# Six low parts of a narrow expert block on GpSimd, three pieces split at a block's end, the seating chain moved

## The diff under test

Narrow blocks: the low part of one piece of the up projection in each of the units 0 to 5 (pieces 3, 7, 13, 19, 25 and 31 of the 42) is subtracted by GpSimd with the same instruction, and TensorE waits for it on a semaphore of its own. All blocks: both splitting engines make pieces 0, 1 and 2 of the next block ahead of the last hidden unit's split, and pieces 3 and 4 behind the gathered tokens. Router: between the selections of the two token tiles one low part is made in place of three; the softmax's tail and the whole seating chain are a function called in the first block, at the start of unit 1; ScalarE waits for `routed` and TensorE for `fold_ready` only behind the first block. The router's small tiles get an earlier place in memory, where they are not overwritten.

```diff
+EARLY = 3
+POOLED = tuple(expert_pieces(j)[1] + 1 for j in range(EU - 1))
+LOW_AT = {False: tuple(range(EP)), True: tuple(q for q in range(EP) if q not in POOLED)}
...
 GpSimd
+        with pool.Fori(0, PAIRS) as i:
+            for q in POOLED:
+                pool.wait_ge(hi_ready, count((i, 2, 2), EP, FRONT + q + 1))
+                nc.gpsimd.tensor_tensor(low[q % RING][:], ring[q % RING][:],
+                                        w_hi[:, (FRONT + q) % SPLITS, :].bitcast(F32), ALU.subtract).then_inc(pool_low, 1)
...
 ScalarE, expert_block
             expert_his(b, at, EP)
+            if follows is not None:
+                expert_his(later(b), 0, EARLY)
             hidden_hi(b, EU - 1, narrow)
             if follows is not None:
                 gathered_hi(later(b), follows == "narrow")
-                expert_his(later(b), 0, AHEAD)
+                expert_his(later(b), EARLY, AHEAD)
...
-        act.wait_ge(routed, 1)
         gathered_hi((None, 0, 0), False)
         no_outputs()
         expert_block((None, 0, 0), False, "wide")
+        act.wait_ge(routed, 1)
...
 VectorE, router
             if a == 0:
-                expert_los((None, 0, 0), 2, AHEAD)
+                expert_los((None, 0, 0), 2, 3)
         nc.vector.tensor_tensor(diff[:], top_v[:, :, 1], top_v[:, :, 0], ALU.subtract).then_inc(diff_ready, 1)
...
         dve.wait_ge(rank_done, 1)
...
             nc.vector.tensor_scalar(pick[:, a, :], iota_s[:], slot_e[:, a, 0:1], None, ALU.is_equal).then_inc(pick_ready, 1)
...
         then(nc.vector.tensor_copy(count_e[:], bank[4][:, TT * NE:(TT + 1) * NE]))
+        expert_los((None, 0, 0), 3, 4)
+        def place_experts():
+            (the gates, fold, the ranks, order_at, count_max, slot_of, gate_of: the chain as it was)
...
 VectorE, expert_block
+                if first and j == 1:
+                    place_experts()
                 if j:
-                    expert_los(b, at, min(g + 2 + AHEAD, EP))
+                    expert_los(b, at, min(g + 2 + AHEAD, EP), narrow)
...
-            expert_los(b, at, EP)
+            expert_los(b, at, EP, narrow)
+            if follows is not None:
+                expert_los(later(b), 0, EARLY, follows == "narrow")
             hidden_lo(b, EU - 1, narrow)
             if follows is not None:
                 gathered_lo(later(b), follows == "narrow")
-                expert_los(later(b), 0, AHEAD)
+                expert_los(later(b), EARLY, AHEAD, follows == "narrow")
...
         gathered_lo((None, 0, 0), False)
+        expert_los((None, 0, 0), 4, AHEAD)
...
 TensorE, expert_in
-            pe.wait_ge(lo_ready, count(b, EP, s + 1))
+            if narrow and q in POOLED:
+                pe.wait_ge(pool_low, count((b[0], 1, 0), len(POOLED), POOLED.index(q) + 1))
+            else:
+                pe.wait_ge(lo_ready, low_count(b, narrow, q))
...
+        expert_block((None, 0, 0), (None, 0, 0), False, "wide")
         pe.wait_ge(fold_ready, 2)
-        expert_block((None, 0, 0), (None, 0, 0), False, "wide")
```

More of the change, by code:

```diff
@@ L120, in build @@
     g0_.close()
+    t_ = ExitStack()
+    logits = sb("logits", [P, TT, NE], F32, t_)
+    top_v = sb("top_v", [P, TT, 8], F32, t_)
+    top_i = sb("top_i", [P, TT, 8], U32, t_)
+    top_f = sb("top_f", [P, TT, 2], F32, t_)
+    diff = sb("diff", [P, TT], F32, t_)
+    p2 = sb("p2", [P, TT], F32, t_)
+    psum_g = sb("psum_g", [P, TT], F32, t_)
+    g1 = sb("g1", [P, TT], F32, t_)
+    g2 = sb("g2", [P, TT], F32, t_)
+    oh = sb("oh", [P, TT, 2, NE], F32, t_)
+    sel = sb("sel", [P, TT, NE], F32, t_)
+    gate_e = sb("gate_e", [P, TT, NE], F32, t_)
+    slot_e = sb("slot_e", [P, TT, NE], F32, t_)
+    count_e = sb("count_e", [P, NE], F32, t_)
+    key_e = sb("key_e", [P, NE], F32, t_)
+    rank_e = sb("rank_e", [P, NE], F32, t_)
+    seat = sb("seat", [P, NE, NE], F32, t_)
+    seat_x = sb("seat_x", [P, TT, NE, NE], F32, t_)
+    count_at = sb("count_at", [P, NE], F32, t_)
+    order_f = sb("order_f", [P, NE], F32, t_)
+    t_.close()
     fold_in = sb("fold_in", [P, 2, N], F32R)
@@ L228, in build @@
     gT_lo = sb("gT_lo", [P, KT, P], F32R)
[L229 to L250, removed]
     e_a = sb("e_a", [P, N])
@@ L297, in build @@
     e_added = sem("e_added")
+    pool_low = sem("pool_low")
     halves_in, halves_done, fold_ready = sem("halves_in"), sem("halves_done"), sem("fold_ready")
@@ L357, in count, with low_count @@
         return first * per + c if var is None else var * (step * per) + (first * per + c)
+    def low_count(b, narrow, q):
+        i = LOW_AT[narrow].index(q) + 1
+        var, step, first = b
+        if var is None:
+            return first * EP + FRONT + i - (PAIRS * len(POOLED) if first >= NE - 1 else 0)
+        if step == 2:
+            return var * (2 * EP - len(POOLED)) + (first * EP + FRONT + i - len(POOLED) * (first > 2))
+        return var * EP + (FRONT + i - PAIRS * len(POOLED))
     def later(b):
@@ L918, in expert_lo, with expert_los @@
                                     w_hi[:, (FRONT + q) % SPLITS, :].bitcast(F32), ALU.subtract).then_inc(lo_ready, 1)
-        def expert_los(b, q0, q1):
-            for q in range(q0, q1):
-                expert_lo(b, q)
+        def expert_los(b, q0, q1, narrow=False):
+            for q in LOW_AT[narrow]:
+                if q0 <= q < q1:
+                    expert_lo(b, q)
         norm(2, QKV0 - 1, QKV0)
@@ L1053, in _ @@
             nc.vector.tensor_scalar(pick[:, a, :], iota_s[:], slot_e[:, a, 0:1], None, ALU.is_equal).then_inc(pick_ready, 1)
[L1054 to L1058, removed]
@@ L1059, in _ @@
-        then(nc.vector.tensor_copy(count_e[:], bank[4][:, TT * NE:(TT + 1) * NE]))
[L1062 to L1091, removed]
+        then(nc.vector.tensor_copy(count_e[:], bank[4][:, TT * NE:(TT + 1) * NE]))
@@ new lines, in _, with seated @@
+        expert_los((None, 0, 0), 3, 4)
+        def place_experts():
+            dve.wait_ge(p2_ready, 1)
+            then(nc.vector.tensor_scalar(psum_g[:], p2[:], 1.0, None, ALU.add))
+            then(nc.vector.reciprocal(g1[:], psum_g[:]))
+            then(nc.vector.tensor_tensor(g2[:], p2[:], g1[:], ALU.mult))
+            for a in range(TT):
+                then(nc.vector.tensor_scalar(gate_e[:, a, :], oh[:, a, 0, :], g1[:, a:a + 1], None, ALU.mult))
+                then(nc.vector.scalar_tensor_tensor(out=gate_e[:, a, :], in0=oh[:, a, 1, :], scalar=g2[:, a:a + 1],
+                                                    in1=gate_e[:, a, :], op0=ALU.mult, op1=ALU.add))
+            nc.vector.tensor_copy(gate_col[:], gate_e[:, :, 0])
+            nc.vector.tensor_scalar(fold[:, HALF:P], ident[:, 0:HALF], 0.0, None, ALU.mult).then_inc(fold_ready, 1)
+            nc.vector.tensor_scalar(fold[:, 0:HALF], ident[:, HALF:P], 1.0, None, ALU.mult).then_inc(fold_ready, 1)
+            dve.wait_ge(pool_narrow, 1 + 2 * NE)
+            then(nc.vector.scalar_tensor_tensor(out=key_e[:], in0=count_e[:], scalar=float(NE), in1=expert_at[:],
+                                                op0=ALU.mult, op1=ALU.add))
+            then(nc.vector.memset(key_e[:, 0:1], float(NE * (T + 1))))
+            then(nc.vector.tensor_tensor(seat[:], key_e[:].unsqueeze(1).broadcast_to([P, NE, NE]),
+                                         key_e[:].unsqueeze(2).broadcast_to([P, NE, NE]), ALU.is_gt))
+            then(nc.vector.tensor_reduce(rank_e[:], seat[:], AX_X, ALU.add))
+            then(nc.vector.tensor_tensor(seat[:], rank_of[:].unsqueeze(2).broadcast_to([P, NE, NE]),
+                                         rank_e[:].unsqueeze(1).broadcast_to([P, NE, NE]), ALU.is_equal))
+            def seated(out_, of, a=0):
+                then(nc.vector.tensor_tensor(seat_x[:, a], seat[:], of.unsqueeze(1).broadcast_to([P, NE, NE]), ALU.mult))
+                then(nc.vector.tensor_reduce(out_, seat_x[:, a], AX_X, ALU.add))
+            seated(order_f[:], expert_at[:])
+            then(nc.vector.tensor_copy(order_at[:], order_f[:]))
+            seated(count_at[:], count_e[:])
+            then(nc.vector.tensor_tensor(count_at[:], count_at[:], more_at[:], ALU.add))
+            then(nc.vector.tensor_reduce(cmax_f[:], count_at[:], AX_X, ALU.max))
+            nc.vector.tensor_copy(count_max[:], cmax_f[:]).then_inc(routed, 1)
+            for a in range(TT):
+                seated(slot_of[:, a, 0:NE], slot_e[:, a, :], a)
+                seated(gate_of[:, a, 0:NE], gate_e[:, a, :], a)
+            then(nc.vector.tensor_copy(gate_of[:, :, NE:BLOCKS], gate_of[:, :, 0:NE]))
+            then(nc.vector.tensor_tensor(slot_of[:, :, NE:BLOCKS], slot_of[:, :, 0:NE],
+                                         more_at[:].unsqueeze(1).broadcast_to([P, TT, NE]), ALU.add))
+            then(nc.vector.tensor_scalar(slot_of[:, :, NE:BLOCKS], slot_of[:, :, NE:BLOCKS], float(P), None, ALU.subtract))
@@ L1130, in add_scattered, with expert_block @@
             nc.vector.tensor_tensor(hs, hs, dst_bank[:], ALU.add).then_inc(e_added, 1)
```

(12 more changed lines are left out.)

## What the kernel has to compute

```python
logits = xf @ router_w
top_vals, top_idx = lax.top_k(logits, 2)
gates = jax.nn.softmax(top_vals, axis=-1)
...
def expert_block(xb, e):      # wg, wu: 8 x 1024 x 3584; wd: 8 x 3584 x 1024
    return (jax.nn.silu(xb @ wg[e]) * (xb @ wu[e])) @ wd[e]
...
y = zeros.at[row_token].add(y_rows * row_gate[:, None])
return rms_norm(h + y)
```

## The kernel as it stood

| | |
|---|---|
| time, median of 3 runs | 1416.26 us (1415.01 to 1432.24) |
| the profiled execution, its own time | 1415.64 us |
| its span | 1413.9 us |
| PE busy | 1317.6 us, 93% |
| DVE busy | 1112.8 us, 79% |
| ACT busy | 883.7 us, 63% |
| POOL busy | 6.8 us, 0% |
| chain that ended last, by engine | PE 68%; DVE 16%; issue 10%; ACT 5% |
| DMA | 419.21 MB, mean 296 GB/s |

### One profiled run, no edit

How to read it: one execution, slowest core, us unless ns; L and a number is a source line. 1 busy time by engine, 2 the same in 40 slices (tenths; PEclk the granted TensorE clock), 3 DMA queues, 4 the chain that set the end, 5 groups by cost and what they waited for, 6 DMA issues and landing times.

```text
span 1413.9 us, 18066 instructions
## 1 busy us (share of the span) xinstructions
PE 1317.6 (93%) x6736; PEld 1101.9 (78%) x6740; DVE 1112.8 (79%) x952; ACT 883.7 (63%) x735; POOL 6.8 (0%) x43
## 2 busy tenths in 40 slices
PE   6999999999969999999898999988999998889995
PEld 5989999978858888788676788866778876777884
DVE  5774554466578886986999898699899869989883
ACT  4334333353346776665897766598686768877771
POOL 0010000000000000000000000000000000000000
PEclk9999999999969999999999999999999999999998
DMA  9654555543178999999899999999999999999940
GB/s 329 208 179 168 187 197 182 181 163 118 57 271 318 357 359 328 335 357 363 303 391 393 393 379 354 326 342 393 395 394 366 359 329 348 396 393 385 358 172 32
DMA packets 194224, 419.21 MB, mean 296 GB/s; under 512 B 8544, under 2 KB 40800, under 8 KB 194144
## 3 DMA queue, kind: packets, MB, share of 16 engines
q1 hardware_dynamic: 193136, 415.83, 80.9%
q10 hardware_dynamic: 1008, 2.24, 0.5%
HBM read 416.99 MB, written 1.05 MB: 296 GB/s over the span
## 4 chain that ended last, share of the span: by engine, by line
PE 68%; DVE 16%; issue 10%; ACT 5%; DVEq 0%; DMA 0%; ACTq 0%
PE bank L1225 58%; DVE low L917 11%; ACT w_hi L585 4%; PE bank L1480 2%; PE bank L1488 2%; PE bank L1528 1%; DVE low L746 1%; DVE e_a L1149 1%; PE bank L1234 1%; PE bank L1399 1%; PE bank L1420 0%; DVE xn L778 0%; DVE newton L766 0%; DVE eT_hi L1120 0%; DVE h L1130 0%
## 5 line engine op out<-in xcount | busy, mean ns | idle before, releaser
L917 DVE TENSOR_TENSOR low<-ring,w_hi 128x2048 fp32r<-128x2048 f32 x336 | 755.7, 2286 | 66.4 <-ACT w_hi L585 66.0
L585 ACT CAST w_hi<-ring 128x2048 fp32r<-128x2048 f32 x336 | 632.8, 1913 | 130.1 <-PE bank L1225 106.0
L1225 PE MATMUL bank<-w_hi,gT_hi 128*128 128x512 f32 x560 | 225.5, 403 | 7.0 <-issue 5.9
L1225 PE MATMUL bank<-w_hi,gT_lo 128*128 128x512 f32 x560 | 222.2, 397 | 0.0
L1225 PE MATMUL bank<-low,gT_hi 128*128 128x512 f32 x560 | 221.9, 396 | 0.0
L746 DVE TENSOR_TENSOR low<-ring,w_hi 128x2048 fp32r<-128x2048 f32 x56 | 126.3, 2287 | 21.7 <-ACT w_hi L503 21.5
L1225 PE MATMUL bank<-xT_hi,w_hi 128*128 128x256 f32 (+1 forms) x512 | 143.3, 280 | 0.0
L1225 PE MATMUL bank<-xT_hi,low 128*128 128x256 f32 (+1 forms) x512 | 143.1, 280 | 0.0
L1225 PE MATMUL bank<-xT_lo,w_hi 128*128 128x256 f32 (+1 forms) x512 | 143.1, 279 | 0.0
L1488 PE MATMUL bank<-w_hi,gT_hi 128*128 128x512 f32 x336 | 138.4, 412 | 0.0
L1488 PE MATMUL bank<-low,gT_hi 128*128 128x512 f32 x336 | 136.0, 405 | 0.0
(11 more groups left out here) (234 smaller groups left out, 1618.3 us busy)
## 6 DMA issues: line engine op xcount, KB each, us to landing
ring<-in_od_exp_wg SPq DMA_DIRECT2D x112, 1024.0 KB, 6.3
ring<-in_od_exp_wu SPq DMA_DIRECT2D x112, 1024.0 KB, 6.2
ring<-in_od_exp_wd SPq DMA_DIRECT2D x112, 1024.0 KB, 6.0
ring<-in_ev_ffn_wg SPq DMA_DIRECT2D x11, 1024.0 KB, 5.1
ring<-in_ev_ffn_wu SPq DMA_DIRECT2D x11, 1024.0 KB, 5.2
ring<-in_ev_ffn_wd SPq DMA_DIRECT2D x11, 1024.0 KB, 4.8
ring<-in_ev_w_in SPq DMA_DIRECT2D x10, 1024.0 KB, 10.3
ring<-in_od_w_qkv SPq DMA_DIRECT2D x5, 1024.0 KB, 5.2
```

What stands on the lines that cost most here:

```text
L585: nc.scalar.copy(w_hi[:, (FRONT + q) % SPLITS, :], ring[q % RING][:]).then_inc(hi_ready, 1)
L917: nc.vector.tensor_tensor(low[q % RING][:], ring[q % RING][:], w_hi[:, (FRONT + q) % SPLITS, :].bitcast(F32), ALU.subtract).then_inc(lo_re ...
L1225: ins = mm(dst, fixed, moving, start=start and i == 0, stop=stop and i == 2)
```

## Forecast, written ahead of the run

The prediction took wide blocks as bound by TensorE and narrow ones by VectorE, with DMA close behind. Its terms, -4 -12 -6 +14, summed to about -8 us: 1408 us, range 1374 to 1434.

## Timing with the edit

Slower: a run takes 0.97% more time than it did.

The changed kernel takes 1430.89 us, median of 20 runs, against 1416.15 us before (20 runs). The ratio is 1.0097, with a 95% interval of 1.0082 to 1.0112: it is slower by 1%. One of the 20 executions took 2608.51 us; it does not move the median.

A forecast was written before the change was run, and what follows sets the result against it.

The forecast's parts named there:

- What bounds the blocks: Expert blocks: wide ones bound by TensorE (126.7 of 128.9 us busy), narrow ones by VectorE (105.0 of 111.0), DMA close behind.
- GpSimd and VectorE exclude each other: Narrow blocks: the two engines cannot read memory at once, so GpSimd's six low parts cost +14 us in three; 6 in 10.
- the +4 to +5: Narrow block: net us added by GpSimd's six low parts if the two engines cannot read memory at once.
- The strongest slower case: Narrow blocks: each GpSimd subtraction holds VectorE for its full length and TensorE waits too, about +14 us each; 1440 us.
- The case in which the engines run side by side: Narrow blocks: with both engines running freely, each falls about 9 us more until DMA binds; near 1378 us.
- Three pieces split early at a block's end: Block ends: early low parts fill VectorE's idle 5.9 us; 4 us in each narrow block, 1 to 2 in wide ones.
- Router and seating chain: Router path 3.4 us shorter with one low part; seating chain paid from first wide block's VectorE slack; about -4 us.

## Review

### Why the prediction was wrong

The forecast was 1408 us, 1374 to 1434, slightly faster. The time, 1430.89 us, lies inside the range but on the other side of the kernel before. Of its terms:

- **What bounds the blocks: right for the second block and for narrow ones that wait for VectorE, too simple for the rest.** The second block, a wide one, stayed TensorE's (126.5 of 126.5 us). Narrow ones followed VectorE: with 110.9 us busy they took 116.8 us, with 102.2 us busy 106.9 us. With 88.9 us busy one took 97.5 us, but there TensorE was busy for longer, 93.6 us.
- **GpSimd and VectorE exclude each other: right as a mechanism, and held for likelier, but its cost was mis-sized. This is the step that failed.** It was put at +14 us and measured +31 us: the changed kernel takes 1430.89 us, and with GpSimd's six subtractions of each narrow block back on VectorE it takes 1399.81 us. This is the main cause of the slower time. Put into the kernel before by themselves, they cost 36 us (1453.34 against 1417.5). What was wrong is the overlap. Of up to 23.5 us of waiting in a narrow block (six subtractions of 3.9 us, scaled from an instruction with one input), part was to be covered by 11 us of VectorE's other work. A subtraction took 4.6 us when VectorE was idle, 27.7 us for six. In the changed kernel VectorE's mean low part was 2503 ns against 2288 over 318 of them, 68 us, or 3.8 us of blocking for each of the 18: 22.8 us in a block, so that only about 5 us were covered. Less the 13.7 us spared that is 9 us a block, 27 in three. The forecast's sum does not come out of its terms either: 23.5 less 11 less 13.7 is -1 us, without any cover it is +10, and the +4 to +5 lies between the two.
- **Where the 31 us lie.** By blocks, the three narrow ones are longer by 9.9, 11.4 and 13.1 us with GpSimd's part, 34.4 in all; what the 7 us beyond VectorE's 27 are made of was not isolated. The wide blocks behind them are shorter by 1.9, 2.8 and 0.9 us. Another 1.8 us lie ahead of the first gather, where both kernels do the same.
- **The strongest slower case, 1440 us**, was this mechanism at +14 us in each narrow block. Its direction was the one that came. The half of it in which TensorE waits for GpSimd's piece did not: in the changed kernel's trace no wait of TensorE ends with one. Its terms sum to 1436 us.
- **The case in which the engines run side by side, near 1378 us.** With GpSimd filling its six pieces with zeros and subtracting 8 columns of each, the kernel took 1378.43 us. That the numbers meet is in part luck: the forecast's other terms had gains of 4 us by the router and seating and of 6 us in the wide blocks, which hardly came, and a fill of 1.8 us is not a subtraction of 4.6.
- **Three pieces split early at a block's end: right as a sum, in part by luck.** 18 us were forecast and 16.6 measured (1416.37 without it, 1399.81 with it, neither with GpSimd's part). The narrow blocks gave 4.2, 5.8 and 5.8 us against 4 each. The wide ones, put at 1 to 2 us less each and 6 in all, gave nothing together: the second and the last block lost 1.7 and 2.6 us, but the two behind narrow blocks grew from 128.7 to 130.4 and from 128.2 to 131.3 us.
- **Router and seating chain: the router's part right, the chain's price wrong.** The forecast was -4 us, with the chain paid from VectorE's slack in the first block. The path from the last instruction ahead of the router to the first gather got 3.4 us shorter, as forecast (16.4 to 13.0 us), but router and chain alone took 1416.37 us against 1417.5, no difference that can be measured (ratio 0.9986 to 1.0005). The chain takes 7.4 us in a row on VectorE, ahead of two low parts and of the hidden unit's low part, and TensorE waited 3.1 us for that last one. The forecast counted VectorE's slack over the whole block; what counted was how early the next piece that TensorE needed stood in VectorE's order.

Signed and summed against the kernel before: about -1 for router and seating, -17 for the early split, +31 for GpSimd's part, +13. The split into terms depends on their order by some us: without GpSimd's part the rest of the change gained 18 us (1417.5 to 1399.81), with it 22 us (1453.34 to 1430.89). The good part of the change was worth 1.3% by itself and was more than eaten by the offload.

### What to carry to other kernels

Before giving part of a busy engine's work to another, ask whether both can read memory at once, and price the offload by what it takes from the first engine: here each instruction of 4.6 us on GpSimd cost VectorE 3.8 us of standing to spare it 2.3. In a trace this shows as a few instructions of one group at two or three times the median duration, with no wait on record. Filling an engine's idle time at a stage's end with work that is ready brought 16.6 us here, although two stages behind grew by 1.7 and 3.1 us. And a serial chain of 7.4 us moved into a stage with slack won nothing, as it stood ahead of a piece that TensorE waited for next; whether it is free behind that piece was not run.

### What the runs showed of the hardware

- The time that an engine stands for the other's reading is inside its instruction's duration: GpSimd's subtraction of 128x2048 is recorded at 4.6 to 6.7 us, 5.9 on average, and VectorE's at up to 6.7 us, with no idle time before it. VectorE's busy time rose by 30 us while it made 18 low parts fewer.
- Not all of VectorE's work was held up. Two of its additions, with one input from SBUF and one from PSUM (the memory of TensorE's results), ran at 0.67 us each, as elsewhere, while GpSimd was inside a subtraction that ended at 708.65 us; the low part behind them was held until then. The lines of GpSimd and of VectorE in the changed kernel:

```profile
703.44 5.21 POOL L508 TENSOR_TENSOR low<-ring,w_hi 128x2048 fp32r<-128x2048 f32 x1 [11.81 <-ACT w_hi L608]
...
704.04 0.67 DVE L1180 TENSOR_TENSOR e_a<-e_a,bank 128x512 f32<-128x512 f32 x1
704.64 0.67 DVE L1159 TENSOR_TENSOR h<-h,bank 128x512 f32<-128x512 f32 x1
705.24 9.97 DVE L942 TENSOR_TENSOR low<-ring,w_hi 128x2048 fp32r<-128x2048 f32 x3
```

- ScalarE was not held up: its 336 high parts in the expert blocks took 1.88 to 1.94 us in the changed kernel, 1.88 to 1.97 before.
- Writes by GpSimd did not hold up subtractions of VectorE, but they held up a copy with one input from SBUF. In the kernel where GpSimd fills and hardly reads, VectorE's timeline has a copy of 2 columns at 0.92 us, beside 0.15 us in the changed kernel, and two comparisons behind it at 0.99 us for 0.47; the copy ends with GpSimd's fill, which runs from 737.35 to 739.15 us. The Trainium skill, page "SBUF — State Buffer", section "Who interferes with whom", counts copies and `tensor_scalar` among what can take both of VectorE's port pairs and so contend with GpSimd. The trace agrees for the copy; of the comparisons it does not tell whether they were held up themselves or stood behind the copy. First the kernel with the fills, then the changed kernel, where GpSimd is idle at that point:

```profile
738.25 0.92 DVE L1128 COPY gate_col<-gate_of 128x2 f32 x1
738.32 0.99 DVE L1131 TENSOR_SCALAR pick<-iota_s,slot_of 128x128 f32<-128x128 f32 x2
...
759.18 0.15 DVE L1127 COPY gate_col<-gate_of 128x2 f32 x1
759.25 0.47 DVE L1130 TENSOR_SCALAR pick<-iota_s,slot_of 128x128 f32<-128x128 f32 x2
```

- With VectorE relieved, another limit was near: at 97.5 us, where GpSimd filled instead of subtracting, the narrow block had TensorE busy for 93.6, and the wide block behind it took 130.4 us at 393 GB/s, where the kernel before took 128.9 us at 373. Whether DMA holds it there was not isolated.
